# Expert loop of a hybrid trunk: gate and up loaded whole, column halves of one matrix, full turns

### What is the reference?

```python
def hier_moe(u, w_group, b_group, w_router, b_router, w_gate, w_up, w_down):
    t = u.reshape(-1, d_)                       # (256, 2048)
    ...                                         # comb (256, 32): weight of each expert for each token
    for gi in range(N_GROUPS):                  # 4 groups of 8 experts
        sl = slice(gi * EXPERTS_PER_GROUP, (gi + 1) * EXPERTS_PER_GROUP)
        hg = jnp.einsum('nd,edf->nef', t, w_gate[sl])      # w_gate (32, 2048, 512)
        hu = jnp.einsum('nd,edf->nef', t, w_up[sl])        # w_up   (32, 2048, 512)
        hid = jax.nn.silu(hg) * hu * comb[:, sl, None]
        out = out + jnp.einsum('nef,efd->nd', hid, w_down[sl])   # w_down (32, 512, 2048)
    return out.reshape(b_, l_, d_)
```

### What was edited?

The first half of the contraction of gate and up together is no longer one load; all of gate is one (4 MB, 32 KB in each partition), and all of up another. Each column half of TensorE takes 256 of the 512 columns of one matrix, so a matmul has 256 columns and there are twice as many; gate is done ahead of up, in bank 0 and bank 1 for every expert. SiLU starts on the end of gate instead of gate and up. The hidden rows lie in 128 partitions x 256, and are turned in two transposes of 128 x 128. Each half of down is a contiguous block of memory. The pieces of experts 1 to 4 follow: up comes in two pieces of 2 MB, in one transfer each, where two transfers of 1 MB made one piece.

```diff
-        half_a, half_b, down_w = [big[0:2], big[4:6]], big[2:4], big[6:8]
+        gate_w, up_w, down_w = [ring[:, 0:2 * BIG], ring[:, 4 * BIG:6 * BIG]], ring[:, 2 * BIG:4 * BIG], big[6:8]
-        hs = region_s[:, 0:512]
-        hid = region_s[:, 512:1024]
-        hid_f = hid.rearrange("p (q j) -> p j q", j=KF)
+        hs = region_s[:, 0:FE // 2]
+        hid = region_s[:, 512:512 + FE // 2]
+        hid_f = hid.rearrange("p (q j) -> p j q", j=KF // 2)
...
-        gate_v = w_gate[0].rearrange("e (p g k) n -> e g p (k n)", p=P, g=2)
-        up_v = w_up[0].rearrange("e (p g k) n -> e g p (k n)", p=P, g=2)
-        down_v = w_down[0].rearrange("e (p g k) n -> e g p (k n)", p=P, g=2)
+        gate_v = w_gate[0].rearrange("e (p k) n -> e p (k n)", p=P)
+        up_v = w_up[0].rearrange("e (p k) n -> e p (k n)", p=P)
+        down_v = w_down[0].rearrange("e (g p k) n -> e g p (k n)", p=P, g=2)
...
-                    sp.wait_ge(a_free, u + ahead - 1)
-                sp.dma_start(half_a[x_][0], expert_of(gate_v, e, ahead, 0)).then_inc(a_full[x_], 16)
-                sp.dma_start(half_a[x_][1], expert_of(up_v, e, ahead, 0)).then_inc(a_full[x_], 16)
+                    sp.wait_ge(gate_done, u + ahead - 1)
+                sp.dma_start(gate_w[x_], expert_of(gate_v, e, ahead)).then_inc(gate_full[x_], 16)
...
                     sp.wait_ge(gu_done, u + ahead)
-                sp.dma_start(half_b[0], expert_of(gate_v, e, ahead, 1)).then_inc(b_full, 16)
-                sp.dma_start(half_b[1], expert_of(up_v, e, ahead, 1)).then_inc(b_full, 16)
+                sp.dma_start(up_w, expert_of(up_v, e, ahead)).then_inc(up_full, 16)
...
-                    for v, view in enumerate((gate_v, up_v)):
-                        sp.dma_start(half_b[v][:, 2048 * h:2048 * (h + 1)], view[u, 1][:, 2048 * h:2048 * (h + 1)]
-                                     ).then_inc((b_half_full, b_full)[h], 16)
+                    part = slice(BIG * h, BIG * (h + 1))
+                    sp.dma_start(up_w[:, part], up_v[u][:, part]).then_inc((up_half_full, up_full)[h], 16)
...
-                    pe.wait_ge(hid_ready, u - 1)
-                for g in range(4):
-                    if x_ == 0:
-
-                        pe.wait_ge(gather_read, 4 * p + g + 1)
+                for quarter in range(4):
+                    is_up, second = quarter // 2, quarter % 2
+                    if quarter == 0 and (not isinstance(u, int) or u > 0):
+
+                        pe.wait_ge(silu_gate, u)
+                    if quarter == 2 and (not isinstance(u, int) or u > 0):
+
+                        pe.wait_ge(hid_ready, u)
...
-                    w_gu = half_a[x_] if g < 2 else half_b
-                    for k in range(4):
-                        k0 = 512 * (4 * (g % 2) + k)
-                        for v in range(2):
-                            last = mm(banks[x_][CAP * v:CAP * (v + 1), :], uTe[:, 4 * g + k, CAP * x_:CAP * (x_ + 1)],
-                                      w_gu[v][:, k0:k0 + 512], start=g == k == 0, stop=g == k == 3)
+                    w = up_w if is_up else gate_w[x_]
+                    for k in range(8 * second, 8 * second + 8):
+                        if x_ == 0 and not is_up and k % 4 == 0:
+
+                            pe.wait_ge(gather_read, 4 * p + k // 4 + 1)
+                        for i in range(2):
+                            c0 = FE * k + FE // 2 * i
+                            last = mm(banks[is_up][CAP * i:CAP * (i + 1), 0:FE // 2], uTe[:, k, CAP * x_:CAP * (x_ + 1)],
+                                      w[:, c0:c0 + FE // 2], start=k == 0, stop=k == KD - 1)
...
-                for f in range(KF):
-                    last = tr(banks[2][:, CAP * f:CAP * (f + 1)], hid_f[CAP:P, f, :], ident[CAP:P, CAP:P])
+                for j in range(KF // 2):
+                    last = tr(banks[2][:, P * j:P * (j + 1)], hid_f[:, j, :], ident)
...
-                    last = mm(banks[to[q]][CAP * v:CAP * (v + 1), :], hidT[:, x_, f, :],
+                    last = mm(banks[to[q]][CAP * v:CAP * (v + 1), :], hidT[:, x_, 2 * (f % 2) + f // 2, :],
...
-            def silu(u, x_):
-
-                act.wait_ge(gu_done, u + 1)
+            def silu(u):
+
+                act.wait_ge(gate_done, u + 1)
...
-                act_fn(hs[CAP:P, :], banks[x_][0:CAP, :], ACT.Silu).then_inc(silu_gate, 1)
+                act_fn(hs, banks[0][:, 0:FE // 2], ACT.Silu).then_inc(silu_gate, 1)
...
-                tt(hid[CAP:P, :], hs[CAP:P, :], banks[x_][CAP:P, :], ALU.mult).then_inc(hid_ready, 1)
+                dve.wait_ge(gu_done, u + 1)
+                tt(hid, hs, banks[1][:, 0:FE // 2], ALU.mult).then_inc(hid_ready, 1)
```

More of the change, by code:

```diff
@@ L306, in hybrid_kernel @@
         sel_wT = region_m[:, 512:768]
-        fin_b = half_a[1][0][:, 0:D]
+        last_down_w = [gate_w[0][:, 0:BIG], gate_w[0][:, BIG:]]
+        fin_b = gate_w[1][:, 0:D]
         junk2 = region_m[:, 768:2816]
@@ L365, in hybrid_kernel @@
         extra_full = [sem(f"extra_full{i}") for i in range(4)]
-        a_full = [sem(f"a_full{i}") for i in range(2)]
-        a_free = sem("a_free")
-        b_full = sem("b_full")
+        gate_full = [sem(f"gate_full{i}") for i in range(2)]
+        gate_done = sem("gate_done")
+        up_full = sem("up_full")
         d_full = [[sem(f"d_full{x_}{i}") for i in range(2)] for x_ in range(2)]
         first_quarter = sem("first_quarter")
-        b_half_free = sem("b_half_free")
-        b_half_full = sem("b_half_full")
-        a2_full = sem("a2_full")
+        up_half_done = sem("up_half_done")
+        up_half_full = sem("up_half_full")
+        gate2_full = sem("gate2_full")
         fin_scaled = sem("fin_scaled")
@@ L554, in _, with expert_of, load_gate @@
             sp.dma_start(h_res, x_v).then_inc(h_loaded, 16)
-            def expert_of(view, e, ahead, half):
-                return view[ahead + e, half] if isinstance(e, int) else view[ahead:NE, half][e]
-            def load_a(e, ahead, u, x_, again=False):
+            def expert_of(view, e, ahead, *half):
+                return view[(ahead + e,) + half] if isinstance(e, int) else view[(slice(ahead, NE),) + half][e]
+            def load_gate(e, ahead, u, x_, again=False):
                 if isinstance(u, int) and u + ahead < 2:
@@ L568, in load_a, with load_up @@
                 else:
-                    sp.wait_ge(a_free, u + ahead - 1)
-                sp.dma_start(half_a[x_][0], expert_of(gate_v, e, ahead, 0)).then_inc(a_full[x_], 16)
-                sp.dma_start(half_a[x_][1], expert_of(up_v, e, ahead, 0)).then_inc(a_full[x_], 16)
-            def load_b(e, ahead, u):
+                    sp.wait_ge(gate_done, u + ahead - 1)
+                sp.dma_start(gate_w[x_], expert_of(gate_v, e, ahead)).then_inc(gate_full[x_], 16)
+            def load_up(e, ahead, u):
                 if isinstance(u, int) and u + ahead == 0:
@@ L579, in load_b, with load_up_in_halves @@
                     sp.wait_ge(gu_done, u + ahead)
-                sp.dma_start(half_b[0], expert_of(gate_v, e, ahead, 1)).then_inc(b_full, 16)
-                sp.dma_start(half_b[1], expert_of(up_v, e, ahead, 1)).then_inc(b_full, 16)
-            def load_b_in_halves(u):
+                sp.dma_start(up_w, expert_of(up_v, e, ahead)).then_inc(up_full, 16)
+            def load_up_in_halves(u):
                 for h in range(2):
                     if h == 0:
-                        sp.wait_ge(b_half_free, u)
+                        sp.wait_ge(up_half_done, u)
                     else:
                         sp.wait_ge(gu_done, u)
-                    for v, view in enumerate((gate_v, up_v)):
-                        sp.dma_start(half_b[v][:, 2048 * h:2048 * (h + 1)], view[u, 1][:, 2048 * h:2048 * (h + 1)]
-                                     ).then_inc((b_half_full, b_full)[h], 16)
+                    part = slice(BIG * h, BIG * (h + 1))
+                    sp.dma_start(up_w[:, part], up_v[u][:, part]).then_inc((up_half_full, up_full)[h], 16)
             def load_d(e, ahead, u):
@@ L603, in load_last_d @@
             def load_last_d(u):
-                sp.wait_ge(a_free, u + 1)
-                sp.dma_start(half_a[0][1], down_v[NE - 1, 1]).then_inc(d_full[1][1], 16)
+                sp.wait_ge(gate_done, u + 1)
+                sp.dma_start(gate_w[0][:, BIG:], down_v[NE - 1, 1]).then_inc(d_full[1][1], 16)
                 for f, full in enumerate((d_full[1][0], last_quarter_full)):
                     part = slice(2048 * f, 2048 * (f + 1))
-                    sp.dma_start(half_a[0][0][:, part], down_v[NE - 1, 0][:, part]).then_inc(full, 16)
+                    sp.dma_start(gate_w[0][:, part], down_v[NE - 1, 0][:, part]).then_inc(full, 16)
             def stream(e, u):
-                load_b(e, 1, u)
+                load_up(e, 1, u)
                 load_d(e, 0, u)
-                load_a(e, 2, u, 0)
-                load_b(e, 2, u)
+                load_gate(e, 2, u, 0)
+                load_up(e, 2, u)
```

(94 more changed lines are left out.)

### What does the profiler show before the change?

The page is one execution under the profiler, slowest core; times in us unless marked ns, Lnnn a source line. Parts: engine busy times, 40 slices in busy tenths (PEclk is TensorE's granted clock), DMA queues, the critical chain, the costliest instruction groups (busy, mean ns, idle before and its releaser), DMA issues.

```text
span 1554.6 us, 19594 instructions
## 1 busy us (share of the span) xinstructions
PE 1529.4 (98%) x8091; PEld 839.3 (54%) x8091; DVE 522.6 (34%) x1113; ACT 232.2 (15%) x485; POOL 55.7 (4%) x58
## 2 busy tenths in 40 slices
PE   9999999999999999999999999999999999999997
PEld 6878777778875445444434434434434434434432
DVE  2566348743583104121321321321321321321323
ACT  3002313222312203000000000000000000000003
POOL 0000121003020000000000000000000000000000
PEclk9999999999999999999999999999999999999999
DMA  9743332141236046999999999999999999999996
GB/s 349 234 163 109 109 109 92 52 160 54 79 110 270 0 189 245 377 404 413 417 428 430 427 429 427 429 427 429 427 430 427 430 427 429 428 429 428 430 427 263
DMA packets 71160, 479.54 MB, mean 308 GB/s; under 512 B 11681, under 2 KB 20402, under 8 KB 42674
## 3 DMA queue, kind: packets, MB, share of 16 engines
q1 hardware_dynamic: 70816, 478.55, 75.3%
q10 hardware_dynamic: 290, 0.23, 0.1%
HBM read 476.66 MB, written 2.10 MB: 308 GB/s over the span
## 4 chain that ended last, share of the span: by engine, by line
PE 79%; DMA 15%; DVE 4%; ACT 1%; issue 1%; SPq 0%; POOL 0%; DVEq 0%; ACTq 0%; POOLq 0%
PE bank L1094 24%; PE bank L762 20%; DMA ring<-in_w_up_dram 13%; PE bank L1119 9%; PE bank L913 7%; PE bank L1174 5%; PE bank L1056 5%; DMA ring<-in_w_down_dram 2%; DVE region_m L1729 1%; PE bank L1112 1%; PE bank L851 1%; PE bank L831 1%; PE bank L1022 1%; PE bank L678 1%; PE bank L854 0%
## 5 line engine op out<-in xcount | busy, mean ns | idle before, releaser
L1094 PE MATMUL bank<-ring,region_m 128*64 128x512 f32 x2048 | 453.1, 595 | 3.9 <-DMA ring<-in_w_up_dram 3.9
L762 PE MATMUL bank<-region_u,ring 128*128 128x272 f32 (+2 forms) x1536 | 369.6, 393 | 0.0
L762 PEld LDWEIGHTS bank<-region_u,ring 128*128 128x128 f32 x1536 | 283.8, 190 | 52.3 <-issue 0.9
L1094 PEld LDWEIGHTS bank<-ring,region_m 128*64 128x64 f32 x2048 | 142.2, 137 | 276.9 <-issue 268.4
L1119 PE MATMUL bank<-region_qy,region_s 128*64 128x512 f32 x992 | 218.4, 592 | 0.5 <-issue 0.5
L1119 PEld LDWEIGHTS bank<-region_qy,region_s 128*64 128x64 f32 x992 | 71.6, 137 | 140.7 <-issue 137.8
L1963 DVE TENSOR_TENSOR region_s<-region_s,bank 64x512 f32<-64x512 f32 x32 | 22.1, 692 | 356.4 <-ACT region_s L1461 356.4
L1056 PEld LDWEIGHTS bank<-region_m,region_u 128*128 128x128 f32 x960 | 108.4, 192 | 12.2 <-issue 12.2
L1174 PE MATMUL bank<-region_m 128*128 128x512 f32 x256 | 114.1, 599 | 0.0
L1056 PE MATMUL bank<-region_m,region_u 128*128 128x128 f32 x960 | 111.2, 277 | 0.0
L1729 DVE SCALAR_TENSOR_TENSOR region_m<-region_qy,cols,region_m 128x256 f32<-128x256 f32 x240 | 106.7, 508 | 1.7 <-DVE region_qy L1757 0.5
(11 more groups left out here) (273 smaller groups left out, 832.5 us busy)
## 6 DMA issues: line engine op xcount, KB each, us to landing
region_qy<-in_w_down_dram SPq DMA_DIRECT2D x62, 2048.0 KB, 19.6
ring<-in_w_gate_dram SPq DMA_DIRECT2D x59, 2048.0 KB, 17.2
ring<-in_w_up_dram SPq DMA_DIRECT2D x59, 2048.0 KB, 21.6
ring<-in_w_in_dram SPq DMA_DIRECT2D x40, 1024.0 KB, 7.5
ring<-in_w_out_dram SPq DMA_DIRECT2D x12, 1024.0 KB, 5.3
ring<-in_w_gate_dram SPq DMA_DIRECT2D x9, 1024.0 KB, 7.1
ring<-in_w_up_dram SPq DMA_DIRECT2D x9, 1024.0 KB, 9.2
ring<-in_w_in_dram SPq DMA_DIRECT2D x16, 512.0 KB, 5.1
```

Of the source, the lines that this page charges most:

```text
L762: last = mm(banks[n % 2][:, 0:width], slot[s][:, 512 * k + P * j:512 * k + P * (j + 1)], uT[:, 4 * g + k, T - width:T], start=g == k == 0, ...
L1094: last = mm(banks[x_][CAP * v:CAP * (v + 1), :], uTe[:, 4 * g + k, CAP * x_:CAP * (x_ + 1)], w_gu[v][:, k0:k0 + 512], start=g == k == 0, s ...
```

### How long did it take before?

| | |
|---|---|
| time, median of 3 runs | 1555.98 us (1554.96 to 1556.04) |
| the profiled execution's own time | 1556.41 us |
| its span | 1554.6 us |
| granted TensorE clock, mean | 0.997 of full speed |
| TensorE busy (PE) | 1529.4 us, 98% |
| its weight loads (PEld, under PE) | 839.3 us, 54% |
| VectorE (DVE) / ScalarE (ACT) / GpSimd (POOL) | 522.6 / 232.2 / 55.7 us |
| read from HBM | 476.66 MB, 308 GB/s over the span |
| chain that ended last | PE 79%, DMA 15%, DVE 4%, ACT 1%, issue 1% |

### Did it help?

New time over old: 0.9971, so close to no change.

| | before | after |
|---|---|---|
| time, median | 1556.01 us (10 runs, 1554.96 to 1559.53) | 1551.88 us (10 runs, 1550.63 to 1553.70) |
| ratio | | 0.9971, 95% interval 0.9961 to 0.9981 |
| span of the profiled execution | 1554.6 us | 1549.8 us |
| late pace of the weight stream | 29.37 us an expert | 29.22 us an expert |
| TensorE's own pace, nothing waited for | 57.82 us a pair | 57.41 us a pair |

By the medians the kernel is 4.1 us (0.27%) faster. Of the nine executions of the kernel before with long loads (the first experiment) one took 2289.61 us at a mean granted clock of 0.646 where the others had 0.996 to 0.998: its ratio leaves that one out, its median of 1553.3 us holds it and would be 1553.1 us without.

The account below looks back on a forecast made before the run. The prediction took the weight stream to set the late pace and end, with TensorE almost level; 2 to 3 us back on the stream and a similar TensorE limit gave 1553.0 us, 1545 to 1563 eight times in ten.

Parts of the forecast that it names:

- faster as the likeliest outcome: Whole kernel: faster by over 0.2% had chance 0.47, within 0.2% 0.30, slower 0.23.
- a gain expected from the first experts: Weight loads of experts 1 to 4: second-half pieces of twice the length were to give 2 to 3 us back.
- The stream sets the late pace and the end: Late expert loop: the weight stream needs 29.40 us an expert against TensorE's 28.91, so DMA sets pace and end.
- The room of TensorE: Expert loop: TensorE has about 0.46 us an expert to give away before it outlasts the weight stream.
- The short pieces of experts 1 to 4 double in length and give 2 to 3 us back: Early stream, slices at 377 to 417 GB/s: second halves in pieces twice as long, estimated 2 to 3 us back.
- the stream's whole term: Weight stream: the 2 to 3 us estimated from doubling the short pieces of experts 1 to 4.
- Longer runs for gate and up later may add some rate, but then TensorE binds: Later gate and up loads: pieces of twice the length may add some rate, unsized, but TensorE then binds.
- TensorE costs between -0.25 and +0.13 us more an expert: TensorE per expert: 0 to 0.38 us more for doubled matmul pairs, 0.25 back from turns; still below 29.40.
- The turns: Turn of the hidden rows on TensorE: from 0.62 to about 0.37 us, 0.25 us back.
- The strongest way to the other side: Weight loads before 256-column matmuls stay partly uncovered, 20 ns a pair: 0.65 us more an expert, TensorE binds, about 1569 us.
- Without DMA waits TensorE would end about 6 us earlier: TensorE's end: 4 us from nine periods, 2 from the last load; 0.13 x 29 gives nearly 4 back.
- ScalarE and VectorE get shorter operations, off the path: ScalarE and VectorE: their operations get shorter, but off the path; no size given.

Follow-up runs that it names:

- the first experiment: Kernel before with only its whole-buffer loads changed, each 4 MB one transfer of 32 KB per partition instead of two of 16 KB: 1553.3 us, ratio 0.9979.

### Why the prediction came out near, and which of its steps missed

The prediction was 1553.0 us (1545 to 1563), faster as the likeliest outcome; measured were 1551.88. The total came out near, while the term that made it was the wrong one: a gain expected from the first experts came, at almost the same size, from all the others. That the two sizes agree is luck.

**The main cause** is the rate of the weight stream in the steady part, which the length of a contiguous run sets. Gate and up arrive in runs of 32 KB for each partition, where they came in 16 KB; the stream so needs 29.22 us an expert and not 29.37. Over the 27 experts that are loaded whole that is an estimated 27 x 0.15 = 4.1 us, and the medians differ by 4.1. The traces show a little less: from 735 to 737 us, where the whole loads into the second buffer begin, to the landing of the last load, three profiled kernels with 16 KB runs took 797.5, 798.0 and 798.4 us, and three with 32 KB runs 795.3, 794.5 and 794.4, about 3.3 us less. With the long loads alone put into the kernel before, its arithmetic unchanged, it took 1553.3 us against 1555.81. With the runs cut back to 16 KB in the changed kernel, in two transfers or in one, it took 1555.73 and 1555.78 us: the gain was gone. With 8 KB it took 1563.21, where the kernel before took 1557.17 in the same series. The late pace follows the number of runs on a DMA engine for each expert: 32 runs 29.22 us, 48 runs 29.36, 80 runs 29.68, which is 9 to 10 ns a run. Whether that time passes in the DMA engine or at the memory, no run separates.

The Trainium skill, "DMA: Bandwidth & Descriptors", section Where 436 GB/s comes from, puts the ceiling of the sixteen ports through which a core's DMA engines reach SBUF at 435 GB/s; the trace agrees, with 431 GB/s in the steady part with long runs and 428 with short ones, so little is left above. The same section names about 358 GB/s as the limit of HBM for one core; the 431 GB/s of this case, where one core runs, are above it.

Step by step:

- *The stream sets the late pace and the end.* Right. Both chains end on the last load, which lands 4.5 us earlier, and taking the stream's rate away took the gain away. The room of TensorE was given as 0.46 us an expert; the two lengths named for it, 29.40 and 28.91 us, make 0.49, and 0.46 goes with the pace over whole pairs, 29.37.
- *The short pieces of experts 1 to 4 double in length and give 2 to 3 us back.* Wrong; this was the stream's whole term. With the short pieces put back, the changed kernel took 1551.37 us and moved 403 GB/s in the early stretch against 404. The low rate there was read as the price of a short run. At 9 to 10 ns a run, the 88 more runs on an engine are 0.8 to 0.9 us, and even that was not seen. The loads of that stretch are issued as TensorE frees the buffers, and the DMA engines' busy share of 0.97 from 620 to 780 us, against 1.01 later, says that they lacked work for a part of it. That explains some 17 of the 29 GB/s missing before the change (an estimate: 428 x 0.97 / 1.01 = 411, where 399 were moved); what costs the rest stays open.
- *Longer runs for gate and up later may add some rate, but then TensorE binds.* This is the step that should have carried the sum, and it was put aside. The rate rose from 428 to 431 GB/s, and TensorE did not bind: it waited 7.3 us for loads after the change against 4.3 before. With the old arithmetic it came nearer to binding: there long runs cut its waits to 1.7 us.
- *TensorE costs between -0.25 and +0.13 us more an expert.* Right, near the lower bound: 57.41 us a pair against 57.82, so -0.20 an expert. The matmuls of the two column halves overlap, and the time of such a pair of records beyond its pure columns was 12 ns at 512 columns (7.02 us / 16 = 438.8 ns, less 426.7 for two times 512 columns at 2.4 GHz) and is 7 ns at 256 (7.06 us / 32 = 220.6 ns, less 213.3), so it went more with the columns than with the number of matmuls. The turns gave 0.28 us an expert back, 0.25 expected.
- *The strongest way to the other side: 20 ns of uncovered weight load a pair, 1569 us.* It did not come. TensorE's weight loads were busy 978 us in place of 839 and stayed under the matmuls: half an expert's gate and up took 7.06 us against 7.02.
- *Without DMA waits TensorE would end about 6 us earlier, so both limits come out 2 to 3 us under the old time.* The 6 us were too many: the waits for loads in the trace of before make 4.3 us in all, and the wait for the last load 0.4 of them, where 2 were given. The closeness of the two limits was right in kind, but after the change they lay 8 us apart and not together: 12.9 us of work added to TensorE moved the time by 5.0. The limits parted because TensorE's work fell, and by more than the stream gained: 0.20 us an expert against 0.15.
- *ScalarE and VectorE get shorter operations, off the path.* Right. They were busy 222.5 and 514.0 us in place of 232.2 and 522.6, and neither stands in the chain of the expert loop before the last load lands.

TensorE's saving is worth nothing that the times show by itself: with all of it kept, and the runs at 16 KB, the time was that of before (ratios 0.9999 and 0.9993, each give or take 0.001). Whether it adds to the gain once the runs are long stays open: long runs with the old arithmetic took 1553.3 us, the whole change 1551.88, and the intervals of their ratios (0.9968 to 0.9989, 0.9961 to 0.9981) overlap.

### What carries over to other kernels?

When a weight stream has its DMA engines busy throughout, count the contiguous runs that each engine moves and multiply by what one costs (here 9 to 10 ns, measured between 8 and 32 KB). Then choose the split of the work so that what is loaded together lies together in memory for each partition. A low rate in a stretch of short runs is no proof that the runs are the cause; look first whether the engines had work there. Where two engines are almost level, equal paces don't decide who ends last; the lead that one has when the steady part begins does, and it is read from when the first wait appears.

### What did the runs show of the hardware?

- A contiguous run of 32 KB to a partition moved as one packet, and still cost less than two of 16 KB: 3936 packets in 200 us against 5886, at 432 against 428 GB/s.
- Matmuls of 256 columns in column halves of TensorE had 7 ns of overhead an overlapped pair where those of 512 had 12. The Trainium skill, "TensorEngine Tiling (Array Packing)", section Instruction Overhead, gives each matmul about 60 cycles of overhead on this chip; here an estimate by it would be 25 ns a matmul at 2.4 GHz if it added to the columns, and the trace shows less than half of it at 512 columns and less than a third at 256.
- In the profiled executions of the two kernels with the arithmetic of before, TensorE's clock fell to half for some 3 us ahead of the expert loop, behind short waits for VectorE and ScalarE; in the six profiles with the new arithmetic it did not, though the same waits stand ahead (TensorE busy 4.02 of the 5 us from 605 to 610, before and after). Windows of before, then of after:
```profile
612.00:614.00 2.00, 2.00 (x11) 2.00 (x11) 1.72 (x10) 2.00 (x3) 0.00 (x0) 0.50 1.03 442
```
```profile
612.00:614.00 2.00, 1.82 (x17) 1.63 (x16) 1.65 (x10) 2.00 (x3) 0.00 (x0) 1.00 0.98 418
```
  The column before the last two is the granted clock, 0.50 (1.2 GHz) against 1.00 (2.4 GHz). Gate-and-up of the first expert began at 620.95 us and at 619.41. The spans of the profiled executions hold these 1.5 us, and so do the 4.5 us by which the last load lands earlier; the median times of 16 KB runs with the new arithmetic and with the old (1555.73 and 1555.81 us) don't show them. Why it fell in some executions and not in others was not tried.
